# Linear attention's entry, head 0 and gated output, and the last norm's inverse root, rearranged in a two-block kernel

### Which function is being tuned?

```python
def gla_mixer(h, w_in, w_a2, b_a, o_gain, w_out):
    proj = h @ w_in
    q, k, v, g, a_lr = jnp.split(proj, [...], axis=-1)        # a_lr: 16 wide
    log_a = jax.nn.log_sigmoid((a_lr @ w_a2) + b_a) / 16.0    # gate logits, 512 wide
    ...
    o = gla_chunked(qh, kh, vh, ah)     # cum = cumsum(log_a) in each chunk; states S_t
    o = rms_norm(o.transpose(0, 2, 1, 3), o_gain).reshape(b_, s_, GLA_VAL_DIM)
    return (o * jax.nn.silu(g)) @ w_out

def second_block(...):
    x = first_block(...)                # ends with its own rms_norm
    h = x + gla_mixer(rms_norm(x, norm_mixer[0]), ...)
    h = h + (p[0] @ ple_proj[0]) * jax.nn.sigmoid(rms_norm(h, ple_norm[0]) @ ple_gate[0])
    ...
    return rms_norm(h, final_norm)
```

### Which lines change?

The gate weights `wa2` come in three groups of 16 rows (at rows 0, 32, 64 of 80). ScalarE and VectorE make stacked halves of them and of the low-rank result, so that one float32r product over 80 rows gives hi·hi + hi·lo + lo·hi. The logits stand one step later. The low-rank product runs six steps, then four sums, two steps, four sums. The weight split of VectorE at the entry stands ahead of the norm. Head 0 is written out; the logs and scans of heads 1 to 3 move from the entry to places in head 0. The gated operand's chunks 0 and 1 go to `gvhi`, `gvlo`, chunks 2 to 4 to `sthi`, `stlo`, chunks 5 to 7 stay in `uhi`, `ulo`; the norm's products of `h` stand behind the gate products. The last norm's first guess comes from ScalarE (Ln, Exp), with one Newton step instead of three.

```diff
-        wa2 = sb("wa2", [16, T])
+        wa2 = sb("wa2", [80, T])
+                wa2s, alrs = u3hi[0:80, 0, :], u3hi[0:80, 1, :]
+                gated01 = [q[:, :, :].rearrange("p (c t) d -> p c (t d)", c=2) for q in (gvhi, gvlo)]
+                gated24 = [q[:, 0:6, :].rearrange("p (c a) n -> p c (a n)", a=2) for q in (sthi, stlo)]
+                gated57 = [uhi, ulo]
+                GATED = ((range(0, 2), gated01, 0), (range(2, 5), gated24, 2), (range(5, DC), gated57, 0))
-        SPREAD_AT, LOGITS_AT = 1, 4
+        SPREAD_AT, LOGITS_AT = 1, 5
...
             def gla_gate_logits():        # TensorE
-                pe.wait_ge(alr_ready, 1)
+                pe.wait_ge(stacked_hi, 3)
+                pe.wait_ge(alr_ready, 4)
                 for hh in range(GLA_H):
-                    nc.tensor.matmul(ps[:, 4 + hh, :], wa2[:, hh * P:(hh + 1) * P], alr[0:16, :], start=True,
+                    nc.tensor.matmul(ps[:, 4 + hh, :], wa2s[:, hh * P:(hh + 1) * P], alrs[:, :], start=True,
                                      stop=True).then_inc(la_mm, 1)
...
-                for k in range(DC):
+                def low_rank(k):
                     u_wait(BOTH)(k)
                     gemm(U_ALR, U_ALR % 2, [(0, 0, DC, 0, 2)], 256, uhi, ulo, part=[k])
-                    both_chunk_sums(k)
+                for k in range(6):
+                    low_rank(k)
+                for c in range(4):
+                    both_chunk_sums(c)
+                for k in range(6, DC):
+                    low_rank(k)
+                for c in range(4, DC):
+                    both_chunk_sums(c)
...
+            def gated_gemm(n, added):
+                for b in range(4):
+                    if b >= 2:
+                        pe.wait_ge(h_added, added + 2 * (b - 1))
+                    for ks, (hi, lo), first in GATED:
+                        blocks = [(P * m, 0, DC, -first, 2 * (b % 2) + m) for m in range(2)]
+                        gemm(n + b, (n + b) % 2, blocks, 256, hi, lo, b == 0,
+                             (lambda k: pe.wait_ge(gated, k + 1)) if b == 0 else None, part=ks)
...
             gate_gemm(U_GLAG)
+            gated_gemm(U_GLAO, 72)
             pe.wait_ge(h_normed, DC)
-            residual_gemm(U_GLAO, 72, lambda k: pe.wait_ge(gated, k + 1))
...
             def gla_enter():              # ScalarE
+                act.wait_ge(alr_ready, 1)
+                copy(wa2s, wa2[:, :]).then_inc(stacked_hi, 1)
                 split_static(U_ALR + 2)
                 keep_rms(BOTH, 1, rms_gla)
+                act.wait_ge(alr_ready, 3)
+                copy(alrs[0:16, :], alr[0:16, :]).then_inc(stacked_hi, 1)
+                copy(alrs[64:80, :], alr[0:16, :]).then_inc(stacked_hi, 1)
...
+            def other_gate_logs():        # the four lines that stood at the end of gla_enter
                 own.sync()
                 own.do(A(cum[:, 1:GLA_H, :], cum[:, 1:GLA_H, :], ACT.Exp, scale=-1.0))
...
                     copy(sthi[:, c, :], st[:, c % 2, :]).then_inc(st_hi, 1)
+                if first:
+                    other_gate_logs()
...
                     if b < 3:             # gate_evac
                         split_static(n + b + 2)
+                    if b:
+                        ks, (hi, lo), first = GATED[b - 1]
+                        gated_hi_half(0, ks, hi, first)
...
+                        if layer == 1 and m == DC - 1:
+                            nc.scalar.preload_act_table_set("natural_log_exp_and_others")
+            def out_guess():
+                act.wait_ge(ss_done, 7)
+                own.do(A(rs_y[:, 0, :], out_sums, ACT.Ln, bias=eps_b, scale=1.0 / D))
+                own.sync()
+                A(rs_y[:, 0, :], rs_y[:, 0, :], ACT.Exp, scale=-0.5).then_inc(fy_done, 1)
+                A(rs_half[:, 0, :], out_sums, ACT.Identity, bias=biases[:, 6:7], scale=0.5 / D).then_inc(fy_done, 1)
...
             def gla_enter():              # VectorE
+                V.tensor_copy(alrs, zero_b[0:80, :].to_broadcast([80, T])).then_inc(alr_ready, 1)
+                dve.wait_ge(stacked_hi, 1)
+                V.tensor_tensor(wa2s[64:80, :], wa2[64:80, :], wa2s[64:80, :], ALU.subtract).then_inc(alr_ready, 1)
+                split_static(U_ALR + 2)
                 norm_rms(BOTH)
...
-                    if c == 3:
-                        split_static(U_ALR + 2)
-                    if c == 5:
+                    if c == 1:
+                        dve.wait_ge(stacked_hi, 2)
+                        V.tensor_tensor(alrs[32:48, :], alr[0:16, :], alrs[0:16, :], ALU.subtract).then_inc(alr_ready, 1)
+                    if c == 6:
                         log_decay(0, 2)
...
                 split_static(U_GLA + 2)
-                for hh in range(1, GLA_H):
-                    log_decay(hh, GLA_H + 2)
...
                 split_lo(i * 2 + (U_GLA + 3), (U_GLA + 3) % 2)   # gla_head, behind the states
+                if first:
+                    log_decay(1, GLA_H + 2)
+                    dve.wait_ge(cum_done, 2)
...
                     V.tensor_scalar(og[:, i * 2 + dv, :], ps[:, 6 + dv, :], vec("gla_o_norm", dv), None,
                                     ALU.mult).then_inc(go_done, 1)
+                if first:
+                    for hh in range(2, GLA_H):
+                        log_decay(hh, GLA_H + 2)
+                    dve.wait_ge(cum_done, GLA_H)
...
-            dve.wait_ge(bc_done, BOTH + 2)
             for k in range(4):
                 gate_products(0, range(2 * k, 2 * k + 2), g_evac)
-                norm_out("norm_final", range(2 * k, 2 * k + 2), ps[:, RMS_BANK2, :], h_normed)
                 if 0 < k < 3:
                     split_static(U_GLAG + 2 + k)
-            gated_lo_half(0, range(DC))
+                if k:
+                    ks, (hi, lo), first = GATED[k - 1]
+                    gated_lo_half(0, ks, hi, lo, first)
             split_static(U_GLAG + 5)
+            dve.wait_ge(bc_done, BOTH + 2)
+            norm_out("norm_final", range(DC), ps[:, RMS_BANK2, :], h_normed)
+            dve.wait_ge(h_normed, DC)
             ple_split(0)
...
-            step(V.tensor_scalar(rs_half[:, 0, :], out_sums, 0.5 / D, 0.5 * EPS, ALU.mult, ALU.add))
-            rsqrt(*(t[:, 0:1, :] for t in (rs_half, rs_y, rs_t, rstd)), rs_done)
+            guess, improved = rs_y[:, 0, :], rs_t[:, 0, :]
+            dve.wait_ge(fy_done, 4 * FOX_PAIRS + 1)
+            own.do(V.tensor_tensor(improved, guess, guess, ALU.mult))
...
+            step(V.scalar_tensor_tensor(improved, improved, -1.0, rs_half[:, 0, :], ALU.mult, ALU.mult))
+            V.scalar_tensor_tensor(rstd[:, 0, :], improved, 1.5, guess, ALU.add, ALU.mult).then_inc(rs_done, 1)
```

More of the change, by code:

```diff
@@ L111, in sync, with enter @@
         self.eng.wait_ge(self.sem, self.base + self.n)
-    def enter(self, i, per):
-        self.start, self.per = self.base + self.n, per
+    def enter(self, i, per, first=0):
+        self.start, self.per = self.base + self.n - per * first, per
         self.base, self.n = i * per + self.start, 0
@@ L335, in build @@
         sq_done, acc_done, ss_done = sem("norm_squares"), sem("norm_chunk_sums"), sem("norm_sums")
-        u_free = sem("u_used_by_gla_keys")
+        u_free, stacked_hi = sem("u_used_by_gla_keys"), sem("gla_gate_stacks_hi")
         rs_done, bc_done = sem("norm_rms"), sem("norm_rms_spread")
@@ L1580, in gla_in_hi, with gla_head @@
                 copy(kihi[:, :], kin[:, :]).then_inc(in_hi, 1)
-            def gla_head(i, last=False):
+            def gla_head(i, last=False, first=False):
                 act.wait_ge(kd_tr, i + 1)
@@ L1616, in gate_evac, with gated_hi_half @@
                         split_static(n + b + 2)
-            def gated_hi_half(turn, chunks):
+                    if b:
+                        ks, (hi, lo), first = GATED[b - 1]
+                        gated_hi_half(0, ks, hi, first)
+            def gated_hi_half(turn, chunks, hi=uhi, first=0):
                 for c in chunks:
                     act.wait_ge(prod_done, 8 * turn + c + 1)
-                    copy(uhi[:, c, :], og[:, c, :]).then_inc(gated_hi, 1)
+                    copy(hi[:, c - first, :], og[:, c, :]).then_inc(gated_hi, 1)
             def ple_split(layer):
@@ L1841, in _ @@
             gla_enter()
-            with nc.scalar.Fori(0, GLA_H - 1) as i:
-                own.enter(i, 5)
+            gla_head(0, first=True)
+            with nc.scalar.Fori(1, GLA_H - 1) as i:
+                own.enter(i, 5, 1)
                 gla_head(i)
@@ L1847, in _ @@
             gate_evac(U_GLAG)
-            gated_hi_half(0, range(DC))
             split_static(U_GLAG + 5)
@@ L1871, in _ @@
             ple_gate(1, U_PLE1 + 1)
+            out_guess()
             act.wait_ge(rs_done, 7)
@@ L2327, in lo @@
                     V.tensor_tensor(ulo[:, c, :], pp[:, 5 + c % 2, :], uhi[:, c, :], ALU.subtract).then_inc(u_ready, 1)
[L2329 to L2333, removed]
                 for c in range(DC):
```

(32 more changed lines are left out.)

### What does the profiler show before the change?

One profiled execution on the slowest core, in us unless ns is written; L12 is line 12 of the kernel. 1 busy time (PEld: TensorE's weight loads), 2 busy tenths in 40 slices (PEclk: granted clock), 3 DMA queues, 4 the chain that ended last, 5 costly groups with the idle time before them and its releaser, 6 DMA issues.

```text
span 1435.5 us, 18465 instructions
## 1 busy us (share of the span) xinstructions
PE 1391.9 (97%) x7016; PEld 1170.9 (82%) x7016; DVE 959.9 (67%) x1346; ACT 735.0 (51%) x1041; POOL 60.5 (4%) x74
## 2 busy tenths in 40 slices
PE   7999999999999999999999899999999999999997
PEld 4888887888888888888888799878878888888876
DVE  7999885425554544434467777654879999998574
ACT  6767776232333223222345344334558888888452
POOL 2000000000200000000000000002100000000211
PEclk9999999999999999999999999999999999999998
DMA  5111103222322232223231211322221121211311
GB/s 213 50 59 59 60 1 108 97 89 88 118 77 100 88 117 88 88 88 117 88 105 45 87 59 59 103 88 88 89 88 59 58 88 58 78 68 37 125 60 59
DMA packets 19242, 118.24 MB, mean 82 GB/s; under 512 B 2400, under 2 KB 3680, under 8 KB 5616
## 3 DMA queue, kind: packets, MB, share of 16 engines
q1 hardware_dynamic: 18896, 116.38, 22.9%
q0 software_dynamic: 288, 1.05, 0.2%
HBM read 115.32 MB, written 2.10 MB: 82 GB/s over the span
## 4 chain that ended last, share of the span: by engine, by line
PE 76%; DVE 6%; ACT 2%; issue 1%; DVEq 0%; ACTq 0%
PE ps L523 23%; PE ps L524 23%; PE ps L525 23%; PE ps L1041 1%; PE ps L1074 1%; PE ps L1031 1%; PE ps L1072 1%; DVE wlo L1886 1%; PE ps L1033 1%; PE ps L605 0%; DVE st L2399 0%; PE ps L616 0%; DVE stlo L2402 0%; ACT sthi L1211 0%; DVE pp L2339 0%
## 5 line engine op out<-in xcount | busy, mean ns | idle before, releaser
L523 PE MATMUL ps<-uhi,whi 128*128 128x512 f32 x1100 | 438.7, 399 | 7.3 <-DVE ulo L2436 5.0
L525 PE MATMUL ps<-uhi,wlo 128*128 128x512 f32 x1100 | 431.3, 392 | 0.0
L524 PE MATMUL ps<-ulo,whi 128*128 128x512 f32 x1100 | 431.1, 392 | 0.0
L1886 DVE TENSOR_TENSOR wlo<-wraw,whi 128x2048 fp32r<-128x2048 f32 x104 | 241.1, 2320 | 100.8 <-ACT whi L1211 99.2
L1211 ACT ACTIVATE whi<-wraw 128x2048 fp32r<-128x2048 f32 x105 | 200.4, 1908 | 175.1 <-PE ps L525 173.1
L523 PEld LDWEIGHTS ps<-uhi,whi 128*128 128x128 f32 x1100 | 208.1, 189 | 53.7 <-DVE h L1995 3.8
L525 PEld LDWEIGHTS ps<-uhi,wlo 128*128 128x128 f32 x1100 | 208.0, 189 | 45.0
L524 PEld LDWEIGHTS ps<-ulo,whi 128*128 128x128 f32 x1100 | 208.2, 189 | 40.4
L525 PE MATMUL ps<-hdhi,wlo 128*128 128x512 f32 x256 | 99.6, 389 | 0.0
L524 PE MATMUL ps<-hdlo,whi 128*128 128x512 f32 x256 | 99.6, 389 | 0.0
L523 PE MATMUL ps<-hdhi,whi 128*128 128x512 f32 x256 | 99.6, 389 | 0.0
(11 more groups left out here) (455 smaller groups left out, 2472.8 us busy)
## 6 DMA issues: line engine op xcount, KB each, us to landing
wraw<-wstream SPq DMA_DIRECT2D x105, 1024.0 KB, 4.8
h<-xT SPq DMA_DIRECT2D x4, 512.0 KB, 5.4
outT<-h SPq DMA_DIRECT2D x8, 256.0 KB, 2.9
s5b<-s5p_d SPq DMA_DIRECT2D x1, 1024.0 KB, 11.9
pe_in<-pT POOLq DMA_DIRECT2D x2, 512.0 KB, 3.8
cst_in<-cst_d SPq DMA_DIRECT2D x5, 64.0 KB, 10.1
reset<-cst_d SPq DMA_DIRECT2D x1, 256.0 KB, 11.1
ones<-cst_d SPq DMA_DIRECT2D x1, 64.0 KB, 2.3
```

The costliest lines, as they stand in the source:

```text
L523: nc.tensor.matmul(out, lh, rh, start=start, stop=False, skip_group_check=True)
L524: nc.tensor.matmul(out, lh, rl_, start=False, stop=False, skip_group_check=True)
L525: mm = nc.tensor.matmul(out, ll, rh, start=False, stop=stop, skip_group_check=True)
L1886: V.tensor_tensor(wlo[:, slot, :], wraw[:, slot, :], whi[:, slot, :], ALU.subtract).then_inc(lo_done, 1)
```

### What were the times without the change?

| what | before |
|---|---|
| time, median of 3 runs | 1435.96 us (1435.71 to 1436.37) |
| time of the profiled execution | 1437.27 us |
| span of the profiled execution | 1435.5 us |
| TensorE products busy | 1391.9 us (97%) |
| VectorE busy | 959.9 us (67%) |
| ScalarE busy | 735.0 us (51%) |
| mean granted TensorE clock | 0.991 |
| chain that ended last, lines L523 to L525 | 23% + 23% + 23% |

### Faster or slower?

Change in run time: -0.22%.

| what | before | after |
|---|---|---|
| time, median of 20 executions each | 1435.49 us (1434.73 to 1437.38) | 1433.67 us (1427.2 to 1435.56) |
| ratio, 95% interval | | 0.9978 (0.9968 to 0.9988) |
| time of the profiled execution | 1437.27 us | 1430.08 us |
| span of the profiled execution | 1435.5 us | 1428.3 us |
| mean granted TensorE clock, profiled execution | 0.991 | 0.993 |

The change makes the kernel 0.22% faster, by 0.12% to 0.32%. The predicted 1428 us, with a range up to 1432, was too low. The executions after also spread over 8.4 us, those before over 2.7, and the slower ones have the lower mean clock: 1434.3 us and more at 0.988, under 1430.3 us at 0.992 or 0.993. The profiled execution is one of the faster ones, so its trace has to be read with a second one of the same kernel (first experiment).

The account below looks back on a forecast made before the run. TensorE, busy 97% of the span, was taken to bound the kernel. Terms of 5.1 (gated output product), 0.9 (last norm) and 2 us (entry and heads) summed to 8 us less, 1428 us, 8 times in 10 between 1424.5 and 1432.

Parts of the forecast that it names:

- The gated output product: Gated output product: TensorE's 3.4 us wait for the first low half and 1.7 us of slow stretch go, 5.1 us.
- The last norm: Last norm: three ScalarE and three VectorE steps replace twelve tiny VectorE ones in a 2.4 us wait, about 0.9 us less.
- Head 0: Linear attention's head 0: with the decay scans moved, it gains about 5.4 + 2.5 = 7.9 us.
- The two scans in front of head 1: End of head 0, before head 1's kdlo and gvlo: a new 3.5 us wait and 2.5 us slow stretch.
- the net of the entry and head 0: Linear attention's entry and head 0, with head 1's loss: about 2 us less; the entry least sure, 0 to 6 us.
- its way to the other side: Norm sums and waits in heads 0 and 1 drop the clock, residuals come late: about 1439 us; slower given 0.04.

Follow-up runs that it names:

- first experiment: The changed kernel measured once more with no edit, to get a second trace: 1434.8 us, median of 10, ratio 0.9989 (0.9979 to 0.9999).

### Why was the prediction wrong?

The main cause of the measured outcome: the change joins a part that gains 7.4 us with one that loses 3.7 us by itself, and that one loses mostly by two decay scans that VectorE now does in front of head 1. TensorE waits 3.5 us for them there and then runs at its lower clock. With the gated operand and the last norm changed alone the kernel took 1428.2 us; with the entry and head 0 changed alone 1439.7 us, where the kernel before took 1435.65 and 1435.93 us beside them; the whole took 1433.7, and 1434.8 when measured again. With only the two scans moved to places where VectorE was idle the whole took 1427.8 us, and with the norm's sums of squares put back between the full products as well 1424.6 us.

Point by point:

- The gated output product was to lose a 3.4 us wait and 1.7 us of low clock, 5.1 us. Right: the wait is gone, the clock there is 1.00 where it was 0.53, and the stretch from the last head's turning to the next mixer's first sums is 5.2 us shorter.
- The last norm was to gain 0.9 us. Right: TensorE's wait for `rstd` went from 2.4 to 1.2 us. The price that might have stood against it, loading another function table for Ln and Exp, lies in a wait: the load runs from 1414.74 us for 1.28 us while ScalarE has to wait for the last sum of `h` anyway, and ScalarE idles 0.18 us more before it squares that sum.

```profile
1414.74 1.28 ACT L1692 ACT_TABLE_LOAD   x1
...
1416.20 0.63 ACT L1253 ACTIVATE sq<-h 128x512 f32<-128x512 f32 x1 [0.18 <-DVE h L2507]
...
1419.14 0.26 ACT L1705 ACTIVATE rs_y<-ps,biases 128x4 f32<-128x4 f32 x1 [2.31 <-PE ps L1164]
1419.44 0.21 ACT L1707 ACTIVATE rs_y<-rs_y 128x4 f32<-128x4 f32 x1
...
1420.11 0.16 DVE L2781 SCALAR_TENSOR_TENSOR rstd<-rs_t,rs_y 128x4 f32<-128x4 f32 x1
```

  The Trainium skill, page "ScalarE: Activation LUTs", section "Table sets: the hidden batching unit", says that Ln and Exp lie in one set, so that one load serves both. The trace agrees: there is one load, and Exp starts 0.30 us after Ln.
- These two parts come to 6.4 us in the trace, 6.0 were forecast. Of the 7.4 us that they gained when changed alone up to 1 us may be luck: in the trace of that kernel, and in one of the whole change, the clock does not fall at the last gated chunk, which they leave as it was, and in the trace of the kernel before it does.
- Head 0 was to gain 5.4 + 2.5 = 7.9 us. Nearly right, though the 5.4 stands in no row, where the wait is 4.5: from the spread of the norm's rms to the turning of head 0's outputs it is 55.7 us, 63.1 before, 7.3 less.
- The two scans in front of head 1 were to cost a wait of 3.5 us and 2.5 us of low clock, 6.0 us. Right: the wait is 3.5 us, and heads 1 to 3 take 4.7 us more in one trace of the changed kernel and 6.1 in another, the difference being how soon the clock came back.
- The step that failed is the net of the entry and head 0, "about 2 us less". It measured 3.7 us more alone, and 5.4 to 6.6 us more on top of the late parts (1433.7 and 1434.8 us against 1428.2). The sum for it, 7.9 less 6.0, leaves out everything ahead of the norm's rms. The spread of the rms comes 2.9 us later after the first low-rank product than before in two traces of the changed kernel, 6.2 and 7.5 us later in two kernels with the same order of sums. Of this, 2.5 us are VectorE's weight split, which now stands in front of the norm's chain; they remain with the sums put back and the clock at 1.00. The rest, 0.4 us in the first two and 3.6 and 5.0 us in the others, is TensorE's clock, which falls to its lower level in the four-chunk stretches of norm sums. A short fall costs little there, as TensorE would wait 2.6 us for the norm's `rstd` without it. The prediction had this fall only as part of its way to the other side, at a small chance, and not as a term of the sum.
- With that term the entry comes out 0.3 us slower in the better trace (7.3 less 4.7 less 2.9) and at 4.7 us slower in the worst (the entry changed alone, 176.3 against 171.6 us from the first low-rank product to head 3's turning). So the range was too narrow on its upper side: it held the late parts' gain and an entry that, at the worst, cost nothing.

What stays open: no execution of the whole change of 1434 us or more was caught in a trace. That those are the ones with the long fall of the clock in the sums is argued: from two other kernels (the change with the scans moved, and the entry changed alone), whose traces have a granted clock of 0.69 and 0.64 from the first low-rank product to the rms spread, where the two traced executions of the change have 0.82, and from the 2.7 and 3.2 us that putting the sums back gained.

### What carries over to other kernels?

Moving work out of one wait is worth only what the next wait on the same engine leaves: before placing it, follow that engine to its next deadline, here the low halves of head 1, and look for idle time that ends in a wait for another engine. A run of tiny products that fills a wait can cost the clock of what follows: the same norm sums kept it at 1.00 between full products and lost it in a row. When a change has parts that do not touch, time each alone: the late parts were worth 7.4 us, the whole 1.8.

### What did the runs show of the hardware that was not expected?

TensorE's clock fell while the engine was never idle. In the kernel with the scans moved, TensorE is busy 4.00 of 4.00 us in three stretches in a row from 754 to 766 us, at a granted clock of 0.50 (1.2 GHz). From 750.3 us on it ran 32 products of two columns, six of 512 columns and 32 more of two columns. With the same products one chunk at a time between full ones the clock was 1.00 over the whole entry. The Trainium skill, page "TensorE: Matmul & The Clock Gate", section "Part 1: The HAM clock gate", lets the clock go by how busy TensorE has been of late; by the profile's busy time these rows do not agree with that, since it is full and the clock is at its lower level.

How long the clock stays at its lower level differs between executions of one program. In two executions of the changed kernel the same wait of 3.5 us in head 1 was followed by low clock until 832 and until 835 us, and after the wait for the last gated chunk (1.55 and 1.60 us) the clock fell in one and not in the other. The same sums took 18.5 us to the rms spread in both of these, and 21.8 and 23.1 us in two other kernels with the same entry. The Trainium skill, page "TensorE: Matmul & The Clock Gate", section "Part 1: The HAM clock gate", calls the number of slow products at a kernel's start "run-variable". The traces show the like in the middle of a kernel, and it shows in the times: 20 executions of the changed kernel spread over 8.4 us, and the four of the kernel with both scans and sums moved over 2.9 us.
